# First projections on unnormalized features at three stage borders of a nine-stage kernel on one core

## The edit

It concerns the stages whose predecessor is no expert stage: ffn0, hyb1 and ffn1 (`lifted`). X itself, not the scaled xn, is transposed: the first column half (`lift_pe(.., 0)`) among the last output or down products of the stage before, the second amid the first projection (`head_pe`). ACT and DVE cut it with w as scale ("raw"), and qk0, v0, g0 or gu0 to gu2 take these raw features. PE spreads the 256 reciprocals over the partitions by two products (`spread_pe`), ACT copies them out (RB), and the factor goes in where those projections leave PSUM: in hyb1 into the cos and sin tables of head 0, the scale of v0's copies and an extra DVE product ahead of g0's gate; in an ffn stage two extra DVE products per gu. The scaled features for all later projections are made beside these first ones: `scaled_dve` reads the transposes nT0 to nT6 in their banks, `upper_act` and `lower_dve` cut them. The warming products at these borders go.

```diff
+UNSCALED = {"hyb": ("qk0", "v0", "g0"), "ffn": ("gu0", "gu1", "gu2")}
 def next_half_dve(K, v, st):
-    if nxt:
+    if nxt and not lifted(K, nxt):
 def wait_features(K, pe, st, k):
-        pe.wait_ge(*K.after(f"{st} nT{k} read"))
+        pe.wait_ge(*K.after(f"{st} scaled{k}" if lifted(K, st) else f"{st} nT{k} read"))
...
+def lifted(K, st):
+    return st[:3] in ("hyb", "ffn") and not after_moe(K, st)
+def lift_bufs(K, st):
+    b = norm_bufs(K, st)
+    at = NA - 2056
+    b.H = K.AR[:, at + 8:at + 2056].rearrange("p (k t) -> p k t", k=8)
+    b.RB, b.cosR, b.sinR = (K.AR[:, at - i * 256:at - i * 256 + 256] for i in (1, 2, 3))
+    b.RB2 = b.RB.unsqueeze(1).broadcast_to([128, 2, 256])
+    return b
+def lift_pe(K, pe, st, half):
+    S, ident = K.sig[st, "pe"], K.par("ident", 0, 128)
+    ks = (4 * half, 4 * half + 2)
+    p = {k: bank(K, pe, f"{st} nT{k}") for k in ks}
+    for t in range(2):
+        half_ready(K, pe, st, t, half)
+        for k in ks:
+            for kk in (k, k + 1):
+                o = (kk - k) * 256 + t * 128
+                r = pe.transpose(p[k][:, o:o + 128], K.X[:, t, kk * 128:(kk + 1) * 128], ident)
+            if t:
+                r.then_inc(*S.up(f"{st} nT{k}"))
+def lift_act(K, a, st, half):
+    S, (UH, _) = K.sig[st, "act"], K.raw(st)
+    for k in (4 * half, 4 * half + 2):
+        a.wait_ge(*K.after(f"{st} nT{k}"))
+        for kk in (k, k + 1):
+            o = (kk - k) * 256
+            a.activation(UH[:, kk, :], K.banks[f"{st} nT{k}"][:, o:o + 256], ACT.Copy, scale=K.par("g_" + st, kk)).then_inc(
+                *S.up(f"{st} UH{k}"))
+def lift_dve(K, v, st, half):
+    S, (UH, UL) = K.sig[st, "dve"], K.raw(st)
+    for k in (4 * half, 4 * half + 2):
+        v.wait_ge(*K.after(f"{st} UH{k}"))
+        for kk in (k, k + 1):
+            o = (kk - k) * 256
+            v.scalar_tensor_tensor(out=UL[:, kk, :], in0=K.banks[f"{st} nT{k}"][:, o:o + 256], scalar=K.par("g_" + st, kk),
+                                   in1=UH[:, kk, :].bitcast(F32), op0=MUL, op1=SUB).then_inc(*S.up(f"{st} raw{k}"))
+def head_pe(K, pe, st, j, name):
+    S, b, (UH, UL) = K.sig[st, "pe"], lift_bufs(K, st), K.raw(st)
+    p = bank(K, pe, name)
+    for half in range(2):
+        for n in range(2):
+            hi, lo = parts(K, j + n)
+            if not half:
+                pe.wait_ge(*K.after(f"lo {j + n}"))
+            o = p[:, n * 256:(n + 1) * 256]
+            for k in range(4 * half, 4 * half + 4):
+                if n == 0 and k % 2 == 0:
+                    pe.wait_ge(*K.after(f"{st} raw{k}"))
+                pe.matmul(o, hi[:, k, :], UH[:, k, :], start=k == 0 and n == 0, stop=False)
+                pe.matmul(o, hi[:, k, :], UL[:, k, :], start=False, stop=False)
+                r = pe.matmul(o, lo[:, k, :], UH[:, k, :], start=False, stop=k == 7 and n == 1)
+            if half:
+                r.then_inc(*S.up(f"used {j + n}", name))
+            elif n == 0:
+                lift_pe(K, pe, st, 1)
+def spread_pe(K, pe, st):
+    S, b = K.sig[st, "pe"], lift_bufs(K, st)
+    p = bank(K, pe, f"{st} rb")
+    for t in range(2):
+        pe.wait_ge(*K.after(f"{st} rstd{t}"))
+        r = pe.matmul(p[:, t * 128:(t + 1) * 128], b.ss[:, 6 + t:7 + t].broadcast_to([128, 128]), K.par("ident", 0, 128),
+                      start=True, stop=True)
+    r.then_inc(*S.up(f"{st} rb"))
+def head_act(K, a, st, j):
+    S = K.sig[st, "act"]
+    cut_act(K, a, S, j + 3)
+    lift_act(K, a, st, 1)
+    squares_act(K, a, st, 0, 1)
+    squares_act(K, a, st, 1, 1)
+def first_squares_act(K, a, st):
+    root_ready_act(K, a, st)
+    squares_act(K, a, st, 0, 0)
+    squares_act(K, a, st, 1, 0)
+def spread_act(K, a, st):
+    S, b = K.sig[st, "act"], lift_bufs(K, st)
+    a.wait_ge(*K.after(f"{st} rb"))
+    a.activation(b.RB, K.banks[f"{st} rb"][:, 0:256], ACT.Copy).then_inc(*S.up(f"{st} rb read"))
+def head_dve(K, v, st, j):
+    S = K.sig[st, "dve"]
+    cut_dve(K, v, S, j + 2)
+    lift_dve(K, v, st, 1)
+    cut_dve(K, v, S, j + 3)
+    rstd_dve(K, v, st, 0)
+    rstd_dve(K, v, st, 1)
+def scaled_dve(K, v, st, k):
+    S, b = K.sig[st, "dve"], lift_bufs(K, st)
+    v.wait_ge(*K.after(f"{st} rb read"))
+    for kk in (k, k + 1):
+        o = (kk - k) * 256
+        v.scalar_tensor_tensor(out=b.H[:, kk, :], in0=K.banks[f"{st} nT{k}"][:, o:o + 256], scalar=K.par("g_" + st, kk),
+                               in1=b.RB, op0=MUL, op1=MUL).then_inc(*S.up(f"{st} H{k}", f"{st} nT{k} read"))
+def upper_act(K, a, st, k):
+    S, b, (HH, _) = K.sig[st, "act"], lift_bufs(K, st), K.features(st)
+    a.wait_ge(*K.after(f"{st} H{k}"))
+    a.activation(HH[:, k:k + 2, :], b.H[:, k:k + 2, :], ACT.Copy).then_inc(*S.up(f"{st} HH{k}"))
+def lower_dve(K, v, st, k):
+    S, b, (HH, HL) = K.sig[st, "dve"], lift_bufs(K, st), K.features(st)
+    v.wait_ge(*K.after(f"{st} HH{k}"))
+    v.tensor_tensor(HL[:, k:k + 2, :], b.H[:, k:k + 2, :], HH[:, k:k + 2, :].bitcast(F32), SUB).then_inc(
+        *S.up(f"{st} scaled{k}"))
+def next_lifted(K, st):
+    nxt = K.stage_after(st)
+    return nxt if nxt and lifted(K, nxt) else None
...
 def hyb_pe(K, pe, st):
...
+            if lift and h == 0 and which == 0:
+                head_pe(K, pe, st, c, f"{st} qk00")
+                spread_pe(K, pe, st)
...
         acc = [bank(K, pe, f"{st} v{h}{t}") for t in range(2)]
+        HH, HL = K.moving(f"{st}_v{h}")
...
                 r.then_inc(*S.up(f"used {j}", f"used {j + 1}", f"{st} wo{i}{t}"))
+                if (i, kh, t) == (1, 0, 0) and next_lifted(K, st):
+                    lift_pe(K, pe, next_lifted(K, st), 0)
 def hyb_act(K, a, st):
...
         cut_act(K, a, S, j + 2)
+        if i and next_lifted(K, st):
+            lift_act(K, a, next_lifted(K, st), 0)
         cut_act(K, a, S, j + 5)
+        if i and next_lifted(K, st):
+            first_squares_act(K, a, next_lifted(K, st))
 def hyb_dve(K, v, st):
...
+            if raw and which == 0:
+                v.wait_ge(*K.after(f"{st} rb read"))
+                v.tensor_tensor(cosT, b.cosT, nb.RB, MUL).then_inc(*S.up())
+                v.tensor_tensor(sinT, b.sinT, nb.RB, MUL).then_inc(*S.up())
...
         cut_dve(K, v, S, c + 1 + AHEAD)
-        yield
+        if raw:
+            scaled_dve(K, v, st, 0)
+        yield
 def ffn_pe(K, pe, st):
...
-    for i in range(11):
+    for i in range(9):
+        ready(i)
         for t in range(2):
+            for n in range(2):
+                down(i, t, n)
+    for i in (9, 10):
+        ready(i)
+        for t in range(2):
+            down(i, t, 0)
+    for i in (9, 10):
+        for t in range(2):
+            down(i, t, 1)
+            if (i, t) == (9, 0) and next_lifted(K, st):
+                lift_pe(K, pe, next_lifted(K, st), 0)
 def ffn_dve(K, v, st):
...
+        if i == 10:
+            add(0, 0)
+            add(1, 0)
+            if next_lifted(K, st):
+                lift_dve(K, v, next_lifted(K, st), 0)
         cut_dve(K, v, S, j + 2 if i < 10 else j + 3)
...
+    add(0, 1)
+    next_half_dve(K, v, st)
+    add(1, 1)
```

More of the change, by code:

```diff
@@ L327, in keep, with features, raw, moving @@
                 banks.held[b] = name
+    def features(self, st):
+        if st[:3] == "hyb":
+            return self.HH, self.HL
+        at = 2 * 22 * 256 + 4 * 512
+        return [self.AR32[:, i:i + 2048].rearrange("p (k t) -> p k t", k=8) for i in (at, at + 2048)]
+    def raw(self, st):
+        return self.features("ffn" if st[:3] == "hyb" else "hyb")
+    def moving(self, name):
+        st = name[:4]
+        return self.raw(st) if lifted(self, st) and name[5:] in UNSCALED[st[:3]] else self.features(st)
     def after(self, name):
@@ L2528, in norm_HL_dve @@
     S, g = K.sig[st, "dve"], "g_" + st
+    HH, HL = K.features(st)
     norm_dve(K, v, st)
@@ L2660, in ret_in @@
         for which in range(2):
-            yield from proj_pe(K, pe, S, c + 2 * which, f"{st} qk{h}{which}", first=None if h or which else st)
+            if lift and h == 0 and which == 0:
+                head_pe(K, pe, st, c, f"{st} qk00")
+                spread_pe(K, pe, st)
+                yield
+            else:
+                fresh = not which and h == (1 if lift else 0)
+                yield from proj_pe(K, pe, S, c + 2 * which, f"{st} qk{h}{which}", first=st if fresh else None)
             yield
@@ L2889, in ret_in @@
             cut_act(K, a, S, c + 2 + t + AHEAD)
+            if raw and t == 0:
+                upper_act(K, a, st, 4)
+                upper_act(K, a, st, 6)
             a.wait_ge(*K.after(f"{st} v{h}{t}"))
-            a.activation(VT[:, t, :], K.banks[f"{st} v{h}{t}"], ACT.Copy).then_inc(*S.up(f"{st} v{h}{t} read"))
+            a.activation(VT[:, t, :], K.banks[f"{st} v{h}{t}"], ACT.Copy,
+                         scale=nb.ss[:, 6 + t:7 + t] if raw else 1.0).then_inc(*S.up(f"{st} v{h}{t} read"))
             yield
@@ L3329, in ffn_pe @@
         hi, lo = whole(K, j, 2)
-        pe.wait_ge(*K.after(f"lo {j}"))
```

(25 more changed lines are left out.)

158 lines of the change are left out of this document (105 added, 53 removed).

## The program it belongs to

```python
def rmsnorm(x, w):
    y = x * lax.rsqrt(jnp.mean(x * x, axis=-1, keepdims=True) + EPS)
    return y * w

def hybrid_mixer(h, ...):
    u = h @ w_in                       # q, k, v, g_ret, z, xbc, dt and two gates
    ...                                # rotary, retention, state space scan
    return merged @ w_o

def swiglu(h, w_gate_up, w_down):
    gate, up = jnp.split(h @ w_gate_up, [D_FF], axis=-1)
    return (jax.nn.silu(gate) * up) @ w_down

for l in range(DEPTH):
    h = h + hybrid_mixer(rmsnorm(h, norm_mix_w[l]), ...)
    h = h + swiglu(rmsnorm(h, norm_ffn_w[l]), w_gate_up[l], w_down[l])
return rmsnorm(h, final_norm_w)
```

## The kernel as it stood

| | |
|---|---|
| median of three runs | 2579.13 us |
| the profiled execution | 2580.57 us, its span 2578.8 us |
| busy: PE, DVE, ACT | 87%, 47%, 36% of the span |
| chain that ended last | PE 59%, DMA 27%, DVE 6%, ACT 6% |
| last product of hyb0, ffn0, hyb1, ffn1 starts | 1709.12, 1903.33, 2377.46, 2571.69 us |
| first projection of ffn0, hyb1, ffn1 starts | 1715.07, 1909.94, 2383.41 us |

### Profiler output for the unedited kernel

One profiled execution on the slowest core, in us unless ns is written; L12 is line 12 of the kernel. 1 busy time (PEld: TensorE's weight loads), 2 busy tenths in 40 slices (PEclk: granted clock), 3 DMA queues, 4 the chain that ended last, 5 costly groups with the idle time before them and its releaser, 6 DMA issues.

```text
span 2578.8 us, 37982 instructions
## 1 busy us (share of the span) xinstructions
PE 2251.0 (87%) x16798; PEld 1689.4 (66%) x16798; DVE 1209.9 (47%) x1715; ACT 923.3 (36%) x1315; POOL 1.4 (0%) x6
## 2 busy tenths in 40 slices
PE   8998676667989666676999999999999999999998
PEld 7773122112744221121899999989989999898997
DVE  3543212121873111110565588665456647876554
ACT  4141000001232000000555577554345546865443
POOL 0000000000000000000000000000000000000000
PEclk9999878788999888888999999999999999999999
DMA  7419999999258999999644443445444444344542
GB/s 287 165 58 395 427 428 428 427 428 427 117 249 360 428 428 427 428 427 427 266 164 164 168 159 136 164 179 188 171 180 164 164 150 182 142 154 164 184 176 106
DMA packets 48203, 662.94 MB, mean 257 GB/s; under 512 B 5344, under 2 KB 5600, under 8 KB 7968
## 3 DMA queue, kind: packets, MB, share of 16 engines
q1 hardware_dynamic: 47808, 659.17, 63.6%
q0 software_dynamic: 224, 1.26, 0.1%
HBM read 659.36 MB, written 1.05 MB: 256 GB/s over the span
## 4 chain that ended last, share of the span: by engine, by line
PE 59%; DMA 27%; DVE 6%; ACT 6%; issue 1%; DVEq 0%; SPq 0%; ACTq 0%
DMA ring<-w_dram 27%; PE ps L2476 8%; PE ps L2478 8%; PE ps L2477 8%; PE ps L1932 3%; PE ps L891 3%; PE ps L1355 2%; PE ps L2732 2%; PE ps L2733 2%; PE ps L2734 2%; PE ps L923 2%; PE ps L3340 2%; PE ps L3338 2%; PE ps L3339 2%; ACT r L2453 1%
## 5 line engine op out<-in xcount | busy, mean ns | idle before, releaser
L2464 DVE TENSOR_TENSOR r<-ring,r 128x1024 fp32r<-128x1024 f32 (+2 forms) x376 | 503.9, 1350 | 352.3 <-ACT r L2453 351.7
L2476 PE MATMUL ps<-r 128*128 128x256 f32 x2112 | 607.7, 288 | 5.6 <-DVE r L2536 5.5
L2477 PE MATMUL ps<-r 128*128 128x256 f32 x2112 | 598.6, 283 | 0.0
L2478 PE MATMUL ps<-r 128*128 128x256 f32 x2112 | 598.4, 283 | 0.0
L2453 ACT ACTIVATE r<-ring 128x1024 fp32r<-128x1024 f32 (+2 forms) x376 | 428.5, 1155 | 290.7 <-PE ps L2478 126.9
L891 PE MATMUL ps<-ring 128*32 128x512 f32 x1936 | 298.9, 750 | 180.9 <-DMA ring<-w_dram 180.7
L2476 PEld LDWEIGHTS ps<-r 128*128 128x128 f32 x2112 | 405.2, 192 | 12.3 <-issue 7.3
L2477 PEld LDWEIGHTS ps<-r 128*128 128x128 f32 x2112 | 405.4, 192 | 0.5
L2478 PEld LDWEIGHTS ps<-r 128*128 128x128 f32 x2112 | 405.3, 192 | 0.0
L891 PEld LDWEIGHTS ps<-ring 128*32 128x32 f32 x1936 | 61.4, 124 | 405.1 <-DMA ring<-w_dram 200.9
L1137 DVE TENSOR_TENSOR arena<-ps,arena 128x512 f32<-128x512 f32 x16 | 11.1, 692 | 440.0 <-PE ps L891 440.0
(11 more groups left out here) (446 smaller groups left out, 3067.2 us busy)
## 6 DMA issues: line engine op xcount, KB each, us to landing
ring<-w_dram SPq DMA_DIRECT2D x301, 2048.0 KB, 22.8
arena<-w_dram SPq DMA_DIRECT2D x6, 2048.0 KB, 13.9
ring<-w_dram SPq DMA_DIRECT2D x4, 1024.0 KB, 4.9
arena<-w_dram SPq DMA_DIRECT2D x2, 1536.0 KB, 7.2
x<-x_dram SPq DMA_DIRECT2D x2, 512.0 KB, 3.8
ring<-w_dram SPq DMA_DIRECT2D x2, 512.0 KB, 10.3
out_dram<-x SPq DMA_DIRECT2D x4, 256.0 KB, 2.0
cst<-w_dram SPq DMA_DIRECT2D x1, 973.0 KB, 23.4
```

The costliest lines, as they stand in the source:

```text
L2464: v.tensor_tensor(lo, w, hi.bitcast(F32), SUB).then_inc(*S.up(f"lo {s}", *(["free " + name] if last else [])))
L2476: pe.matmul(out, hi[:, k, :], K.HH[:, k, :], start=k == 0, stop=False)
L2477: pe.matmul(out, hi[:, k, :], K.HL[:, k, :], start=False, stop=False)
L2478: r = pe.matmul(out, lo[:, k, :], K.HH[:, k, :], start=False, stop=k == 7)
```

## Expected

PE bounds the last stages, so its border gains and losses move the end one for one. -2 x 3.2 + 6.65 + 1.7 + 3.0 = +4.95 on 2580.57, less 1.44 for the median: 2584.1 us, range 2580.5 to 2588.5.

## Measured

Run time stayed within half a per cent, up by 0.15%.

The changed kernel takes **2585.07 us** (median of 18 runs, 2579.4 to 2587.24), the kernel before, beside it on the same chips, 2581.61 us (18 runs, 2577.0 to 2583.79): ratio **1.0015**, 95% interval 1.0008 to 1.0021, so 2.1 to 5.4 us slower. The profiled execution takes 2586.94 us (span 2585.1), against 2580.57 (2578.8).

What follows compares the result with a forecast made beforehand.

Steps and rivals of the forecast that it cites:

- The gain into ffn: Borders hyb0 to ffn0 and hyb1 to ffn1: PE's 5.9 us gap becomes 2.7, so 3.2 us won at each.
- DVE's extra work, cost 0: gu0 to gu2 of the ffn stages: DVE's 10.0 us of added work fits in the 34 us, cost 0.
- DVE late: Rival, gu1 to gu3: DVE falls behind, tiles come late, 1.4 us in each ffn stage, 2586.9 us; chance 0.17.
- Step 10: End of ffn0's and ffn1's down products: PE stands 1.8 us for the weight tile of the last round.
- ffn0 to hyb1: Border into hyb1: the gap is eaten and v0 starts late, a loss of 6.65 us (5.65 to 7.65).
- raw4: Hyb1's first projection: PE waits 2.4 us for the second column half of the raw features.
- stand: Ahead of hyb1's v0: PE idles 6.3 us until DVE's first two scalings free nT0's bank for v01.
- stand covered: Rival, ahead of hyb1's v0: "nT0 read" comes before 1922, so no stand and no clock loss, 2576.1 us; chance 0.09.
- The clock: Behind the stand at hyb1's v0: half clock costs 1.7 us; rival, clock holds, term 0, 2582.4 us, chance 0.20.
- ffn1 to fin: End of ffn1: step 10's 1.8 us wait and a later d01 delay the last addition, loss 3.0 us (2.5 to 3.5).

Runs made afterwards that it cites:

- the first kernel: The changed kernel, but v01 of hyb1 takes the bank of the spread factors instead of nT0's: 2574.47 us, ratio 0.9978 to the kernel before.
- the fifth: The changed kernel, plus six extra warming products on PE ahead of the wait for v01's bank in hyb1: 2582.82 us, ratio 1.0009 to the kernel before.
- last kernels: The changed kernel with v01's bank changed, ffn1's old end, and ffn0's table and first squares ahead of the first half's copies: 2569.45 us, ratio 0.9952 to before.
- the old end: The changed kernel, but ffn1's down products and additions in the order of before, ffn0's still turned: 2582.2 us, ratio 1.0003 to the kernel before.

## Looking back

### Why the prediction was right, and where a size was off

- **The gain into ffn** (3.2 each): 3.28 twice.
- **DVE's extra work, cost 0**: PE's only rests between u0 and step 10 are the 1.60 ahead of it. The rival "DVE late" is false.
- **Step 10** (1.8): 1.60 idle, 1.84 by the starts, released by DVE's rest of that tile, in ffn0 and ffn1.
- **ffn0 to hyb1** (6.65): 6.72. raw4 2.20 (2.4), stand 6.31 (6.3). The prediction's own pieces from 1906.3 to the point where PE runs out of work, 12 products, eight transposes and 12 products, add up to 3.8 and not to the 4.1 that it took; measured it is 4.06 (1905.23 to 1909.29). That the bank is the cause is shown by the first kernel, that DVE's scaling releases it by the fifth. The rival "stand covered" is false by itself, and is what the first and last kernels make true.
- **The clock** (1.7): 1.97, the difference that the warming products make (13.28 to 11.31); the term was 0.3 too small. The rest of the 2.37 in that row, 0.40 (11.31 against 10.91 before), stays when the clock is whole, 0.29 of it because v0's products step 0.2333 instead of 0.2272. The Trainium skill, "TensorE: Matmul & The Clock Gate", Part 1, has an idle array fall to half its clock; the stand of 6.31 agrees (0.50). Borders with work in them went either way, which the prediction, from one of them in the earlier trace rows, did not see.
- **ffn1 to fin** (3.0): 3.06, and old again with the old order. The 4.2 us from d01's end to the last product's that the prediction gives for before is d00's; d01's is 12 products, 2.8. The sum doesn't use it.
- **The term that was missing**: the features' new place, -1.20 in each ffn stage. The prediction counted the gate and up products as unchanged, at 0.12 each, because only their waits seemed to change; "features" returns another tensor in the changed kernel. The sum, 4.95, less 2 x 1.20, plus 0.67 in the clock's row, less 0.20 within hyb1, less 0.03 in the other rows and 0.06 behind the last addition, is the late part's +2.93.

So the mechanism was right, and the sum was about 2 us too high for one missing term. That 2585.07 lies within 1 us of the forecast is partly luck: the kernel before took 2581.61 in these runs and not the 2579.13 on which the forecast stood, and these 2.5 us make up for the 2 that the sum was too high. The shift itself is 3.46 by the medians, where 4.95 was forecast. The prediction took 0.2% for about what a measurement tells from no change; 18 runs of each tell 0.15% from it (0.08% to 0.21%). The clock's two values, 1.7 and 0, which the prediction took for rivals at v0, are not rivals there: both profiles with that stand show the fall. They are both there at raw4's wait of 2.20, for which the prediction has no clock term: the profile of after shows 0, and three other profiles 1.5. How often a run has the one or the other is open; the medians aren't resolved beyond that, and the account of the profile of after holds for a run without it.

### What to carry to other kernels

When buffers are handed out by age, an operand that must live longer can make some later, unrelated step wait for its last reader; follow the hand-out to that step, since a name in a queue of banks can cost more than the change wins (here 8.3 against 6.6), and one line may mend it. Where new work enters a hand-written queue, ask what it pushes back: the table, squares and cuts that stood ahead of the second half's copies on ACT cost PE 2.20 us, and 0.20 once part of them went first. And when a change moves an operand to another tensor, compare the product's step before and after, even where no wait changes.

### What the runs showed that was not expected

- **The step of a product depends on the tensor its operands lie in.** Moving operand of 256 in r: 0.1202; in arena: 0.1185. With 512 wide moving weights in r it goes the other way by the place of the stationary features: v0 steps 0.2272 with both in r (1921.65 to 1932.33 before, 47 steps), and 0.2333 with the features in arena (1922.84 to 1933.34 with the warming products, 45 steps). The changed kernel has both: its head 1, by the same lines but with scaled features in r, steps 0.2273 (1967.77 to 1975.27, 33 steps). The place of the stationary features was not moved by itself. Why, no run here tells; address and tensor weren't tried apart.
- **The same rest leaves the clock whole in one profile and halves it in another**: 1.00 before and in the kernel that lifts only into the ffn stages, 0.50 in the one with only the features moved, behind the same four rests of 0.26 to 1.28 us; 1.00 in after and 0.58 to 0.72 in three others, behind 2.20. It costs 1.4 to 1.5 us each time. The Trainium skill, same page and part, says that the gate runs by itself, not from a kernel's start, and that the count of slow products varies with it. The two profiles with the stand of 6.31 agree, with ten slow products after and nine with the old end; that this is why the wait of 2.20 costs nothing in one profile isn't shown. Of the empty stand of 6.31 both profiles that have it show the half clock (0.50 over 1927 to 1931 after; 0.50 over 1924 to 1927 with the old end).
